# A hybrid encoder layer: the modulation rows of both later groups move from the pooling stage into the first stage

**Trace summary.** One profiled execution on the slowest core, in us unless ns is written; L12 is line 12 of the kernel. 1 busy time (PEld: TensorE's weight loads), 2 busy tenths in 40 slices (PEclk: granted clock), 3 DMA queues, 4 the chain that ended last, 5 costly groups with the idle time before them and its releaser, 6 DMA issues. The chain is left out here.

```text
span 3511.3 us, 61012 instructions
## 1 busy us (share of the span) xinstructions
PE 3187.4 (91%) x22604; PEld 2932.6 (84%) x22604; DVE 1989.2 (57%) x3345; ACT 1445.7 (41%) x2433; POOL 268.0 (8%) x273
## 2 busy tenths in 40 slices
PE   4999997589999999786895999999999999999997
PEld 2999997168877788554785999999999999999997
DVE  4656663568887789443563445454445445454443
ACT  2344442068877788333232323323232322323231
POOL 0000001011111111110000000020002000020001
PEclk7999998689999999898997999999999999999999
DMA  5566565844343431696777322252223322242221
GB/s 189 200 224 239 204 226 172 283 106 118 82 117 82 116 82 35 200 327 216 201 224 234 104 84 84 86 183 87 86 90 138 131 84 84 93 176 94 85 84 38
DMA packets 350295, 499.23 MB, mean 142 GB/s; under 512 B 24944, under 2 KB 282488, under 8 KB 343481
## 3 DMA queue, kind: packets, MB, share of 16 engines
q1 hardware_dynamic: 338253, 453.81, 41.3%
q0 software_dynamic: 11904, 43.79, 3.4%
HBM read 377.14 MB, written 107.95 MB: 138 GB/s over the span
## 5 line engine op out<-in xcount | busy, mean ns | idle before, releaser
L2272 PE MATMUL c_psu<-c_hT,c_up_hi 128*128 128x272 f32 x4096 | 682.7, 289 | 29.3 <-DVE c_up_lo L2194 19.8
L2272 PEld LDWEIGHTS c_psu<-c_hT,c_up_hi 128*128 128x128 f32 x4096 | 582.8, 189 | 30.5 <-DVE c_up_lo L2194 20.2
L2214 DVE TENSOR_TENSOR c_ffT<-c_ffT,c_psd 128x544 f32<-128x544 f32 x512 | 369.4, 721 | 398.3 <-PE c_psd L2289 392.0
L2154 ACT ACTIVATE c_relu<-c_psu 128x544 f32<-128x544 f32 x128 | 80.0, 625 | 997.3 <-PE c_psu L2272 997.3
L2289 PE MATMUL c_psd<-c_a_hi,c_dn_hi 128*128 128x272 f32 x2048 | 423.7, 288 | 3.6 <-DVE c_ffT L2214 3.6
L2272 PE MATMUL c_psu<-c_hT,c_up_lo 128*128 128x272 f32 x2048 | 425.6, 289 | 0.0
L2289 PE MATMUL c_psd<-c_a_hi,c_dn_lo 128*128 128x272 f32 x2048 | 423.9, 288 | 0.0
L2289 PE MATMUL c_psd<-c_a_lo,c_dn_hi 128*128 128x272 f32 x2048 | 422.2, 288 | 0.0
L632 PE MATMUL p_psm<-p_whi,p_hT_hi 128*128 128x384 f32 (+1 forms) x952 | 323.4, 340 | 16.8 <-DVE p_wlo L525 9.9
L2289 PEld LDWEIGHTS c_psd<-c_a_hi,c_dn_hi 128*128 128x128 f32 x2048 | 322.0, 188 | 4.5 <-DVE c_ffT L2214 3.4
L2289 PEld LDWEIGHTS c_psd<-c_a_lo,c_dn_hi 128*128 128x128 f32 x2048 | 321.9, 189 | 0.0
(11 more groups left out here) (234 smaller groups left out, 5206.8 us busy)
## 6 DMA issues: line engine op xcount, KB each, us to landing
c_up_raw<-in_w_up_dram SPq DMA_DIRECT2D x64, 1024.0 KB, 5.5
c_dn_raw<-in_w_down_dram SPq DMA_DIRECT2D x64, 1024.0 KB, 4.7
p_raw<-in_w_in_dram SPq DMA_DIRECT2D x24, 1536.0 KB, 7.2
s_krows<-in_cache_k_dram SPq DMA_DIRECT2D x16, 1536.0 KB, 6.7
s_vrows<-in_cache_v_dram POOLq DMA_DIRECT2D x16, 1536.0 KB, 7.6
o_wm<-in_w_mod_dram SPq DMA_DIRECT2D x16, 1024.0 KB, 6.9
q_split<-p_split SPq DMA_DIRECT2D x34, 384.0 KB, 2.3
k_split<-p_split SPq DMA_DIRECT2D x34, 384.0 KB, 2.4
```

Of the source, the lines that this page charges most:

```text
L2154: act.activation(r[:, g, :].rearrange("p (h n) -> p h n", h=2), ps_u[g][:, :, 0:HW], ACT.Relu).then_inc(relu_done, 1)
L2214: dve.tensor_tensor(out, out, ps_d[d % 2][:, :, 0:HW], ALU.add).then_inc(dn_free, 1)
L2272: last = pe.matmul(ps_u[g][:, half, 0:HW], w[p][:, k, f], x[:, k, half * HW:(half + 1) * HW], start=(k == 0 and j == 0), stop=(k == KT - 1 ...
```

**Old kernel.**

| what | value |
|---|---|
| three timed runs | 3517.43, 3521.07, 3524.07 us |
| profiled execution, span from first to last instruction | 3511.3 us |
| TensorE matmul busy, share of span | 3187.4 us, 91% |
| mean granted TensorE clock (share of full) | 0.954 |
| first stage (start to the projection's first instruction) | 0 to 42.01 us |
| pooling stage (its first instruction to that of the attention) | 600.34 to 686.50 us |
| weight loads of modulation: first stage, pooling stage | 8 and 16, of 1024 KB each |

**Reference program.**

```python
def trunk_layer(x, c, pool_hist, past_k, past_v, past_logf, pos0, ...):
    mod = jax.nn.silu(c) @ w_mod + b_mod              # w_mod: 1024 x 6144, float32
    sh1, sc1, g1, sh2, sc2, g2 = jnp.split(mod, 6, axis=-1)
    h = modulate(rms_norm(x), sh1, sc1)
    proj = h @ w_in
    ...
    pool_y, pool_state = pool_mixer(u, pool_hist, pos0, w_pool, pool_scale)
    att = fox_...(q, k, v, cumsum(logf))              # bias from running sums of log forget gates
    mix = jnp.concatenate([pool_y, att.reshape(B, T, ATT_WIDTH)], axis=-1)
    x = x + g1[:, None, :] * (mix @ w_out)
    h2 = modulate(rms_norm(x), sh2, sc2)
    ff = jnp.square(jax.nn.relu(h2 @ w_up)) @ w_down
    x = x + g2[:, None, :] * ff
    return x, k, v, logf, pool_state
```

**Change tried.** The first stage makes all three groups. The pooling stage loses its ring, its matmuls, its bias additions and its stores of modulation rows, and the DRAM copy of the transposed conditioning vectors goes with its store and its load. The 16 loads, 128 matmuls and 8 stores themselves stay as they were; the first stage's loop runs 24 times where it ran 8 times.

```diff
--- before.py
+++ after.py
@@ -104,7 +104,7 @@
 def modulation(nc, t, sems):
 
 
-    NG, W, CT = 1, MOD_W, MOD_TILES
+    NG, W, CT = MOD_GROUPS, MOD_W, MOD_TILES
     DEPTH = 3
     with ExitStack() as ctx:
         sb = lambda name, shape, dt=F32: ctx.enter_context(nc.sbuf_tensor(name, shape, dt))
@@ -143,14 +143,12 @@
                 if n >= DEPTH:
                     sp.wait_ge(w_used, n - DEPTH + 1)
                 load_mod_weights(sp, t, wm[:, n % DEPTH, :], g, k, w_in[n % DEPTH])
-            sp.wait_ge(cT_ready, 1)
-            sp.dma_start(t["cT"], cT[:]).then_inc(stored, 16)
             for g in range(NG):
                 sp.wait_ge(mod_ready, CT * (g + 1))
                 for j in range(CT):
                     col = (g * CT + j) * W
                     sp.dma_start(t["mod"][:, col:col + W], mo[32 * j:32 * j + C, g, :]).then_inc(stored, 16)
-            sp.wait_ge(stored, 16 * (NG * CT + 1))
+            sp.wait_ge(stored, 16 * NG * CT)
 
         @block.gpsimd
         def _(pool):
@@ -679,16 +677,6 @@
         ps = [ctx.enter_context(nc.psum_tensor(f"o_ps{i}", [P, 4 * P], F32)) for i in range(8)]
 
 
-        GROUPS = range(1, MOD_GROUPS)
-        DEPTH = 3
-        EARLY = 11
-        cT = sb("o_cT", [P, KT, C])
-        wm = sb("o_wm", [P, DEPTH, MOD_TILES * MOD_W])
-        bm = sb("o_bm", [P, len(GROUPS), MOD_W])
-        mo = sb("o_mo", [P, len(GROUPS), MOD_W])
-        cT_in, bm_in, wm_used, mod_ready = (sems("o_" + n) for n in ("cT_in", "bm_in", "wm_used", "mod_ready"))
-        wm_in = [sems(f"o_wm_in{i}") for i in range(DEPTH)]
-
         u_in, hist_in, w_in, lf_in, lc_in, new_in = (sems("o_" + n) for n in (
             "u_in", "hist_in", "w_in", "lf_in", "lc_in", "new_in"))
         zeroed, ident0, ready, turned, out_of_bank = (sems("o_" + n) for n in (
@@ -718,12 +706,6 @@
             sp.dma_start(t["pool_p"], t["u"][SEQ - HIST:SEQ, :]).then_inc(stored, 16)
             sp.dma_start(t["pool_s"], t["u"][SEQ:ROWS, :].rearrange("(b n) c -> b n c", n=NEW)[:, 1:, :]
                          ).then_inc(stored, 16)
-            sp.dma_start(cT[:], t["cT"]).then_inc(cT_in, 16)
-            load_mod_bias(sp, t, bm, GROUPS, bm_in)
-            for n in range(len(GROUPS) * KT):
-                if n >= DEPTH:
-                    sp.wait_ge(wm_used, n - DEPTH + 1)
-                load_mod_weights(sp, t, wm[:, n % DEPTH, :], GROUPS[n // KT], n % KT, wm_in[n % DEPTH])
             for half in range(2):
                 for a, b in ((0, 1024), (1024, ROWS)):
                     sp.wait_ge(y_ready, 5 * half + (2 if a == 0 else 5))
@@ -731,12 +713,7 @@
             sp.wait_ge(nf_ready, 2)
             sp.dma_start(t["nF_p"], nf[:]).then_inc(stored, 16)
             sp.dma_start(t["nF_s"], nfs[:]).then_inc(stored, 16)
-            for i, g in enumerate(GROUPS):
-                sp.wait_ge(mod_ready, MOD_TILES * (i + 1))
-                for j in range(MOD_TILES):
-                    col = (g * MOD_TILES + j) * MOD_W
-                    sp.dma_start(t["mod"][:, col:col + MOD_W], mo[32 * j:32 * j + C, i, :]).then_inc(stored, 16)
-            sp.wait_ge(stored, 16 * (8 + len(GROUPS) * MOD_TILES))
+            sp.wait_ge(stored, 16 * 8)
 
         @block.gpsimd
         def _(pool):
@@ -761,16 +738,7 @@
         def _(pe):
             pe.wait_ge(ident0, 2)
 
-            def modulate(tiles):
-
-                pe.wait_ge(cT_in, 16)
-                for m in tiles:
-                    pe.wait_ge(wm_in[m % DEPTH], 16 * (m // DEPTH + 1))
-                    modulate_tile(pe, ps[6 + m // KT], cT, wm[:, m % DEPTH, :], m % KT).then_inc(wm_used, 1)
-
             for n, (kind, half, g) in enumerate(turns):
-                if n == n_z:
-                    modulate(range(0, EARLY))
                 bank = ps[n % 4]
                 if n >= 4:
                     pe.wait_ge(out_of_bank, n - 3)
@@ -797,7 +765,6 @@
                         last = pe.transpose(bank[0:STREAMS * HEADS, P * i:P * i + P],
                                             lc[:, 4 * g + i, :, :].rearrange("p b h -> p (b h)"), ident[:])
                 last.then_inc(turned, 1)
-            modulate(range(EARLY, len(GROUPS) * KT))
             pe.wait_ge(w_in, 16 * 5)
             for half in range(2):
                 pe.wait_ge(mixed_ready, half + 1)
@@ -893,16 +860,6 @@
             dve.tensor_tensor_scan(nf[:], nl[:], zero[0:HEADS, :], 0.0, ALU.add, ALU.add).then_inc(nf_ready, 1)
             dve.tensor_tensor_scan(nfs[:], nls[:], zero[0:STREAMS * HEADS, 0:KEYS], 0.0, ALU.add, ALU.add
                                    ).then_inc(nf_ready, 1)
-            dve.wait_ge(bm_in, 16 * MOD_TILES)
-            for i, g in enumerate(GROUPS):
-                dve.wait_ge(wm_used, KT * (i + 1))
-                for j in range(MOD_TILES):
-
-                    one = 1.0 if (g * MOD_TILES + j) * MOD_W // D == 4 else 0.0
-                    rows = slice(32 * j, 32 * j + C)
-                    dve.scalar_tensor_tensor(mo[rows, i, :], ps[6 + i][rows, :], one, bm[rows, i, :],
-                                             ALU.add, ALU.add).then_inc(mod_ready, 1)
-
 
 
 QB = 4
@@ -2326,7 +2283,6 @@
     t.update(outs)
     inner = lambda name, shape, dt=F32: nc.dram_tensor(name, shape, dt).ap()
     t["mod"] = inner("mod", [1 + STREAMS, 6 * D])
-    t["cT"] = inner("cT", [P, KT, C])
     for name in ("q_split", "k_split", "v_split"):
         t[name] = inner(name, [ROWS, HEADS, 2 * HD], F32R)
     t["q_nat"] = inner("q_nat", [ROWS, ATT])
```

**Estimate beforehand.** Weight loads were taken to bound the first stage's loop, and VectorE's chain the pooling stage once its weights go. 44 us added less 22 given back is 22 slower: 3521 + 22 = 3543 us, range 3536 to 3550.

**Outcome.** New time over old: 1.0075, so slower.

The kernel took 3546.85 us after the change (3543.25 to 3547.38), against 3521.07 before: 25.8 us more, a ratio of 1.0075 with a 95% interval of 1.0051 to 1.0099. The profiled execution after took 3547.38 us by its own time and 3545.5 us from first to last instruction.

The account below looks back on a forecast made before the run.

Parts of the forecast that it names:

- The loads are serial in the first stage: First stage: nothing runs beside the loop, so sixteen more turns lie wholly on the path, 44 us at 2.77 us each.
- Their price of 44 us: First stage: sixteen added turns at the pooling stage's 2.77 us each cost 44 us; at 3.06 us, 49.
- Pooling gives back much less than the loads take: Pooling stage: the loads ran beside VectorE's chain, the next limit, so about 22 us come back, not 44.
- the way out that the prediction named: Pooling: VectorE's chain shortens 11+ us without loads; first-stage turns 2.5 us; 40 us added against 33 back, about 3528 us.
- The gain of 22 us there: Pooling stage: products begin 17 us sooner and eight stores of 5.17 us issue go, about 22 us given back.
- 17 was reckoned: Pooling stage: products begin at about 649 us, after VectorE's chain and log forget gate copies, instead of 666.05: 17 us sooner.
- issue time of 5.17 us: End of the pooling stage: dropping the eight stores of modulation rows saves their 5.17 us of issue.

**Why the prediction of about 22 us slower was nearly right.**

**The loads are serial in the first stage: right, and the main cause.** The prediction held that sixteen more loads lie wholly on the path where nothing runs beside them. The first stage grew from 42.0 to 89.2 us. The kernel before with only this part of the change took 41.6 us more on the chip. With the sixteen loads left out of the changed kernel, the stage took 58.1 us and the kernel 3520.46 us, no longer clear of the 3524.04 us of the kernel before in the same series (ratio 0.9989, 0.9977 to 1.0001). So the loads add 31 us of the growth; without them the sixteen turns alone take TensorE 16 us, at the faster clock that it had there.

**Their price of 44 us: a little small.** It was taken from the pooling stage, 2.77 us a turn. The turns took 2.95 us, 47 us for sixteen. With eight buffers in place of three all but one of the later turns came 2.48 us apart, the first stage shrank by 14 us to 75.2 and the kernel was 11.0 us slower than before instead of 25.8. So a turn is 2.48 us of transfer, and the rest of the 2.95 comes from a ring of three buffers that lets the DMA engines pause. The stage's eight turns before the change carried this already, at 3.06 us for the last ones; the prediction had that number and chose the pooling stage's instead.

**Pooling gives back much less than the loads take, because VectorE's chain bounds it: right.** Without the weights TensorE waited 28.80 us for VectorE and the stage took 67.2 us instead of 86.2. With only this part of the change the stage took 67.1 us and the kernel 22.2 us less than before. The loads had run beside a chain of VectorE that takes its time in any case: from its first sum to its last result it took 28.59 us with the loads and 28.58 us without. With that the way out that the prediction named, a chain held up by the loads that shortens by 11 us, falls too.

**The gain of 22 us there: 3 us too large.** The products began 16.1 us sooner in the stage, where 17 was reckoned: VectorE's chain itself started 0.7 us later in the stage than before (18.57 us against 17.84). The eight stores of modulation rows were booked at their issue time of 5.17 us. But they were issued while the store of the running sums before them was still landing (the DMA engines moved 195 GB/s from 681.0 to 682.5 us, in the midst of these eight stores of 18 KB each): after that store's issue the next stage began 7.35 us later with the eight stores and 5.3 us later without, so they were worth 2 us. The remaining 0.9 us is the stretch from the first product to the end of that store's issue, 13.1 us before and 12.2 after.

Both misses, 3 us in the cost and 3 us in the gain, go the same way, so the forecast did not come near because errors cancelled. The sum by the traces is 47.2 - 19.0 - 1.6 = 26.6 us for the three first stages, and 25.8 was measured. The projection's 1.6 us stood in no term of the forecast; the change does not touch its work, and it took 556.7 to 560.2 us in the six traces. That the sum comes so close is partly chance, since the whole spans of the two profiled executions differ by 34 us: the one before, 3511.3 us, was shorter than all nineteen timed ones of the kernel before in the later series (spans of 3514.3 to 3527.1).

What stays open is the span of the later stages, whose work the change does not touch: 2824.8 us in the trace before, 2832.4 after, and 2826.1 to 2833.0 in the four other kernels. Most of the 7.6 us is in the attention of the streams, and there it is TensorE's time. Before, this stage took 205.6 us, with TensorE's matmuls busy for 153.1 us at a granted clock of 0.89; after, 212.4 us, with 160.6 us at 0.85. With the first stage's part alone it took 204.6 us (clock 0.90), with pooling's part alone 205.8 (0.89), and in the changed kernel with fewer loads or with more buffers 209.2 and 209.3 (0.87 in both). So the three traces with both parts of the change are 3 to 8 us longer there than the three without, in the order of the clock. Whether that is scatter from one execution to the next or something that both parts bring about together is not shown, with one trace of each kernel; it is of the size of the 6.4 us by which the whole change (25.8 us) exceeds its two parts measured alone (41.6 - 22.2 = 19.4).

The Trainium skill, on the page "DMA: Bandwidth & Descriptors", section "Specifications", gives a fabric ceiling of 435 GB/s. The trace agrees: 1 MB (1,048,576 bytes) every 2.48 us is 423 GB/s, though single slices of 2.25 us read up to 441. The section "Where 436 GB/s comes from" of the same page says that between HBM and SBUF a limit of about 358 GB/s binds, which is a stack's 716 GB/s halved over two cores; with this core alone at work the trace shows more, 408 GB/s or above in every slice of 2.25 us from about 7 to 65 us with eight buffers, and the measurement decides.

**What to carry to other kernels.**

A load costs its whole transfer time in a stage that has nothing else to do, and only what sticks out beyond the longest other chain in a stage that has; before moving work to a common place, compare the idle engines on both sides and not the count of instructions, which here stayed the same. Read a loop's price from its own stage: the distance of its turns there, pauses of its ring included. A store at the end of a stage is worth the time by which it delays the barrier, not its issue time, when another store is still landing.

**What the runs showed of the hardware.**

TensorE's granted clock was lower where the loop had gaps: 0.63 while the turns waited for loads, and 0.85 while seventeen turns ran back to back, where one turn took 1.02 us instead of mostly 1.90. In the loop with loads a turn of 1.90 us still ended before the next load at 2.48 us. Whether the lower clock cost time there is not shown all the same: a longer turn also frees its buffer later, and the sync engine waited for TensorE to free one before 21 of the 24 loads. The deeper ring moved landing times from 7.2 to 17.9 us in the median while turns without a pause stayed 2.48 us apart, so the time from issue to landing says little about the rate once several loads are in flight.
